# Attention's products with v once per four tiles of queries, 512 columns wide

## The chip, the cores and the metric

One core of one Trainium2 chip runs the whole program. The metric is device microseconds (us) for one execution, lower is better. The core has five engines with instruction streams of their own, which wait for each other through semaphores: TensorE (PE; its weight loads are listed as PEld), VectorE (DVE), ScalarE (ACT), GpSimd (POOL) and SyncE (SP), which issues most DMAs.

## The reference, cut to what matters

The program computes a first block (convolution, pooling, differential attention, a mixture of experts) and then a second block of two layers. The change is in the attention of those two layers. With 1024 tokens, four heads, and blocks of 128 queries, each head computes, without a causal mask:

```
s = einsum('bqhd,bkhd->bhqk', qn, k_nope) + einsum('bqhr,bkr->bhqk', qr, k_r)
prob = softmax(s * scale, axis=-1)
o = einsum('bhqk,bkhd->bqhd', prob, v)        # v: 1024 x 128 for a head
y_mla = o.reshape(B, S, 512) * silu(gate_a)
h = h + concat([y_mla, y_gla], -1) @ w_out
```

## The kernel before

The 1024 queries are eight tiles of 128, and four heads make 32 tiles of queries a layer. A hand-written software pipeline runs over steps g = 0 to 33 (`STEPS`). Each engine has its own copy of the loop, in its own fixed order; nothing is reordered.

At step g TensorE first makes the scores of tile g against all 1024 keys: ten matmuls of 512 columns (L1928 to L1932), of which the float32 operands are split into an upper and a lower part of a shorter type. Then it does the "fills" of that step: a projection piece for the next head (kind "p", steps 0 to 23, eight pieces j = 0 to 7 a head; j = 2 and 3 are the rope pieces) and, at some steps, a product with v (kind "v"). Last it transposes the probabilities of tile g - 1, eight blocks of 128x128 (L1947).

VectorE at step g normalises the probabilities of tile g - 1 (L2526, L2527), reduces the scores of tile g to the row maximum (L2530, L2531), moves the fills out of PSUM (L2491 the lower part of a projection piece, L2455 to L2500 the rope pieces, L2503 the product with v, multiplied by the gate), and writes the lower half of the split of the transposed tile (L2544, two halves). ScalarE at step g computes the exponential of tile g with its row sum (L1449), the upper part of a projection piece (L1425), and the upper half of the split of the transposed tile (L1463), which VectorE's lower half reads. At steps 4 and 12 ScalarE also rounds weights for a later head (`up_hi`, L1408), and POOL makes their lower half. In steps 26 to 33 ScalarE and VectorE round the output weights as well.

The transposed, split probabilities lie in two buffers, `PTa` and `PTb`, each for two tiles of queries: `[P, 2, KD, 2 * P]`, upper and lower half, eight blocks of keys, 256 columns of queries. A product with v takes one buffer: for each of eight blocks of keys three matmuls (upper x upper, upper x lower, lower x upper), in all 24, each with 256 moving columns, summed in one PSUM bank. `accumulate_split` (its matmuls are L105, L106 and L107) is used for every split product in the program. Product G needs tiles 2G and 2G + 1 and stands at step 2G + 3, so at the odd steps 3 to 33, and two PSUM banks serve all the fills in turn (`bank(f % 2)`).

After the last product ScalarE and VectorE split the mixed activations (`mix_hi`, L1437, and `mix_lo`, L2515), and TensorE multiplies them with the output weights, tile by tile; VectorE adds each result to H (L2557). SP loads the output weights in two halves. The second half lands where `PTa` lies, and its load waits for product 14 of the 16 of a layer; the loads of the residual H stand behind it in SP's queue.

Of the kernel before, what the change touches and what calls it, by code (L numbers as in the profile page):

```python
# [7 lines left out]
F32R = mybir.dt.float32r  # L8
I32 = mybir.dt.int32
U32 = mybir.dt.uint32  # L10
ALU = mybir.AluOpType
# [4 lines left out]
P = 128  # L16
S = 1024
D = 1024
NT = S // P
KD = D // P  # L20
HALF = 512
# [89 lines left out]
def program(nc, A, out):  # L111
    ctx = ExitStack()
    with ctx:
# [6 lines left out]
        def sems(name, n):  # L120
# [6 lines left out]
        MIX = sb("MIX", [P, KD, S])  # L127
# [7 lines left out]
        HTr = nc.alloc_sbuf_tensor_at("HT_hi", [P, KD, S], F32R, offset=big + row)  # L135
# [18 lines left out]
                 nc.alloc_sbuf_tensor_at("UQb_hi", [P, 3, 2 * P], F32R, offset=X_at + 4 * 5 * S)]  # L154
        uq_lo = [nc.alloc_sbuf_tensor_at("UQa_lo", [P, 3, 2 * P], F32R, offset=WF_at + 4 * 2048),
                 nc.alloc_sbuf_tensor_at("UQb_lo", [P, 3, 2 * P], F32R, offset=WF_at)]
        PTr = [nc.alloc_sbuf_tensor_at("PTa", [P, 2, KD, 2 * P], F32R, offset=WT_at + 4 * 4 * S),
               nc.alloc_sbuf_tensor_at("PTb", [P, 2, KD, 2 * P], F32R, offset=X_at + 4 * 6 * S)]

        w1_hi = [(nc.alloc_sbuf_tensor_at("W1a_hi", [P, 4, HALF], F32R, offset=X_at + 4 * 8 * S),  # L160
                  nc.alloc_sbuf_tensor_at("W1d_hi", [P, 4, HALF], F32R, offset=X_at)), None]
# [33 lines left out]
        def bank(b, n=HALF, at=0):  # L195
            return ps[:, b, at:at + n]
# [183 lines left out]
        FILLS = [("p", 0, j) for j in range(8)]  # L380
        STEPS = 4 * NT + 2
        for g in range(STEPS):
            if g // NT + 1 < 4 and g < 4 * NT:
                FILLS.append(("p", g // NT + 1, g % NT))
            if g >= 3 and g % 2 == 1:
                FILLS.append(("v", (g - 3) // 2, 0))
        NF = len(FILLS)
        FI = {f: i for i, f in enumerate(FILLS)}

# [295 lines left out]
        def _(sp):  # L685
# [109 lines left out]
            def layer(L):  # L795
# [37 lines left out]
                    up_weights(h)  # L833
                sp.wait_ge(f_ready, L * NF + FI[("p", 3, 7)] + 1)
                sp.dma_start(WT[:, 0, :, :], A["w_out_2"][ds(L, 1), :, 0:HALF].rearrange("a (k p) c -> p (a k) c", p=P)).then_inc(wo_w[0], 16)
                sp.wait_ge(f_ready, L * NF + FI[("v", 14, 0)] + 1)
                sp.dma_start(WT[:, 1, :, :], A["w_out_2"][ds(L, 1), :, HALF:D].rearrange("a (k p) c -> p (a k) c", p=P)).then_inc(wo_w[1], 16)
                sp.wait_ge(a_s, L * 4 * NT + 4 * NT)
                for half in range(2):
# [215 lines left out]
        def _(act):  # L1055
# [221 lines left out]
            def layer(L):  # L1277
# [166 lines left out]
                for g in range(STEPS):  # L1444
                    if g < 4 * NT:
                        act.wait_ge(a_neg, L * 4 * NT + g + 1)
                        if g >= 2:
                            act.wait_ge(a_t[1], L * 4 * NT + g - 1)
                        act.activation(xn[:, g % 2, :], psf[:, (2 + 2 * (g % 2)) * HALF:(4 + 2 * (g % 2)) * HALF], ACT.Exp, scale=MLA_SCALE,  # L1449
                                       bias=sm[:, g % 2, 1:2], accum_out=sm[:, g % 2, 2:3]).then_inc(a_e, 1)  # L1450
                    if g < 3 * NT:
                        fill(f)
                        f += 1
                    if g >= 3 and g % 2 == 1:
                        f += 1
                    if 1 <= g <= 4 * NT:
                        q = g - 1
                        G = q // 2
                        if G >= 2 and q % 2 == 0:
                            act.wait_ge(f_ready, L * NF + FI[("v", G - 2, 0)] + 1)  # L1460
                        for i in range(2):
                            act.wait_ge(a_t[i], L * 4 * NT + q + 1)
                            act.activation(PTr[G % 2][:, 0, 4 * i:4 * i + 4, (q % 2) * P:(q % 2 + 1) * P], quads(6 + i), ACT.Copy).then_inc(pt_hi, 1)  # L1463
                    if g in (4, 12):
                        up_hi(g // 8 + 2)
                    if g >= STEPS - KD:
                        weights_hi(0, g - (STEPS - KD))

                fv = FI[("v", 4 * NT // 2 - 1, 0)]
                act.wait_ge(f_evac[fv % 2], fill_evac(L, fv))  # L1470
                act.wait_ge(f_ready, L * NF + NF)
                for t in range(3):
# [37 lines left out]
        def _(pe):  # L1510
# [246 lines left out]
            def layer(L):  # L1757
# [121 lines left out]
                def fill(f):  # L1879
                    kind, h, j = FILLS[f]  # L1880
                    pe.wait_ge(f_evac[f % 2], L * (NF // 2) + f // 2 + 1)
                    o = bank(f % 2)
                    if kind == "p":
                        s, hs = h % 2, slice((j % 2) * HALF, (j % 2 + 1) * HALF)
                        if j == 0:
                            pe.wait_ge(uql_ready, C_DONE + L * 4 + h + 1)
                            pe.wait_ge(uw[s], L * 128 + 64 * (h // 2) + 64)
                        if j < 4:
                            cs = slice((j // 2) * P, (j // 2 + 1) * P)
                            mm = accumulate_split(pe, o, [(uq_hi[s][:, k, cs], uq_lo[s][:, k, cs], cq_hi[:, k, hs], cq_lo[:, k, hs]) for k in range(3)])  # L1890
                        elif j < 6:
                            mm = accumulate(pe, o, [(ukv[s][:, k, 0:P], c_kv[k][:, hs]) for k in range(2)])
                        else:
                            for t in range(4):
                                ts = slice((4 * (j % 2) + t) * P, (4 * (j % 2) + t + 1) * P)
                                mm = accumulate(pe, bank(f % 2, P, t * P), [(c_kv[k][:, ts], ukv[s][:, k, P:2 * P]) for k in range(2)])
                    else:
                        G = h
                        hd = G // 4
                        for i in range(2):  # L1900
                            pe.wait_ge(a_tev[i], L * 4 * NT + 2 * G + 2)
                            fv = FI[("p", hd, 6 + i)]
                            if fv % 2 != f % 2:
                                pe.wait_ge(f_evac[fv % 2], fill_evac(L, fv))
                        s = 4 * (hd % 2)
                        mm = accumulate_split(pe, bank(f % 2, 2 * P), [(HTr[:, s + 3, k * P:(k + 1) * P], Hlo[:, s + 1, k * P:(k + 1) * P], PTr[G % 2][:, 0, k, :], PTr[G % 2][:, 1, k, :])
                                                                       for k in range(KD)])
                    mm.then_inc(f_ready, 1)
                pe.wait_ge(l_c, L * 2 + 2)
# [5 lines left out]
                for g in range(STEPS):  # L1915
                    if g < 4 * NT:
                        h, b, s = g // NT, g % NT, 4 * (g // NT % 2)
                        if b == 0:
                            for j in (4, 5):
                                fv = FI[("p", h, j)]  # L1920
                                pe.wait_ge(f_evac[fv % 2], fill_evac(L, fv))
                        if g >= 2:
                            pe.wait_ge(a_e, L * 4 * NT + g - 1)
                        for half in range(2):
                            hs = slice(half * HALF, (half + 1) * HALF)
                            qs = slice(b * P, (b + 1) * P)
                            o = bank(2 + 2 * (g % 2) + half)
                            pe.matmul(o, HTr[:, s, qs], HTr[:, s + 2, hs], start=True, stop=False)  # L1928
                            pe.matmul(o, HTr[:, s, qs], Hlo[:, s + 2, hs], start=False, stop=False)  # L1929
                            pe.matmul(o, Hlo[:, s, qs], HTr[:, s + 2, hs], start=False, stop=False)  # L1930
                            pe.matmul(o, HTr[:, s + 1, qs], kr_hi[:, hs], start=False, stop=False)  # L1931
                            mm = pe.matmul(o, HTr[:, s + 1, qs], kr_lo[:, hs], start=False, stop=True)  # L1932
                        mm.then_inc(a_s, 1)
                    if g < 3 * NT:
                        fill(f)
                        f += 1
                    if g >= 3 and g % 2 == 1:
                        fill(f)
                        f += 1
                    if 1 <= g <= 4 * NT:  # L1940
                        q = g - 1
                        pe.wait_ge(a_p, L * 4 * NT + q + 1)
                        for half in range(2):
                            if q >= 1:
                                pe.wait_ge(a_tev[half], L * 4 * NT + q)
                            for k in range(4):
                                tp = pe.transpose(bank(6 + half, P, k * P), xn[:, q % 2, (4 * half + k) * P:(4 * half + k + 1) * P], ident[:, :])  # L1947
                            tp.then_inc(a_t[half], 1)
# [33 lines left out]
        def _(dve):  # L1982
# [387 lines left out]
            def layer(L):  # L2370
# [113 lines left out]
                def fill(f):  # L2484
# [14 lines left out]
                        hc.link(dve.tensor_copy(HTr[0:64, s, hs], rot))  # L2499
                        o = dve.tensor_tensor(HTr[64:P, s, hs], rot, HTr[0:64, s, hs].bitcast(F32), ALU.subtract)  # L2500
                    else:
                        mm = MIX[:, h // 4, (h % 4) * 2 * P:(h % 4 + 1) * 2 * P]
                        o = dve.tensor_tensor(mm, bank(f % 2, 2 * P), mm, ALU.mult)  # L2503
                    o.then_inc(f_evac[f % 2], 1)

                def weights_lo(i, k):
# [15 lines left out]
                for g in range(STEPS):  # L2522
# [9 lines left out]
                    if g < 3 * NT:  # L2532
                        fill(f)
                        f += 1
                    if g >= 3 and g % 2 == 1:
                        fill(f)
                        f += 1
                    if 1 <= g <= 4 * NT:
# [73 lines left out]
```

## Time and profile before

| | |
|---|---|
| median of 3 runs | 2466.77 us (2462.74 to 2467.83) |
| the profiled execution, its own time | 2459.57 us |
| its span, first to last instruction | 2457.8 us |
| mean granted TensorE clock | 0.974 of full speed |
| TensorE busy | 92% of the span, 11196 matmuls |
| VectorE, ScalarE, POOL busy | 57%, 46%, 19% |

A busy TensorE is one with a matmul in its pipeline; consecutive matmuls overlap, so the duration of one is longer than the distance between the starts of two. The granted clock has two levels, 1.2 and 2.4 GHz; the profile gives it as a share of the higher one. The attention of the two layers lies at about 1298 to 1510 us and 2045 to 2258 us of the span.

### The profile page before, as it was taken

The page shows a single profiled execution, that of the slowest core. Times are in us where ns is not written, and L with a number is a line of the kernel's source. Part 1 is how long each engine was busy: PE and PEld are TensorE (multiplying, and loading weights), DVE is VectorE, ACT ScalarE, POOL GpSimd, SP SyncE. Part 2 cuts the span into 40 slices and gives each one's busy share as a digit, 9 for nine tenths or more (in the row PEclk, how much of TensorE's full clock was granted, in tenths as well). Part 3 has the DMA queues.
Part 4 walks back from the last instruction along what each step waited for, and adds up shares of the span by engine and source line. Part 5 has one row for each costly group of instructions (what it writes and reads, how often), then busy time and mean ns, then how long its engine had stood idle before and what let it go on. Part 6 is the DMA issues. An engine that isn't in the chain of part 4 may idle for free.

```text
span 2457.8 us, 30109 instructions
## 1 busy us (share of the span) xinstructions
PE 2262.9 (92%) x11196; PEld 1782.8 (73%) x11196; DVE 1404.4 (57%) x2157; ACT 1127.7 (46%) x1768; POOL 454.8 (19%) x492
## 2 busy tenths in 40 slices
PE   8998797988999975999999998999999999997998
PEld 5777565864777754778877886887777877886886
DVE  4578367336777756467327775355367327775363
ACT  5222377224666645666444434245566443435142
POOL 1047344111222213211220000001211220000000
PEclk9999999999999996999999999999999999999999
DMA  6210110125999875111110013113111110013012
GB/s 201 99 35 1 69 69 1 20 95 190 390 391 385 335 269 203 35 35 35 46 37 22 1 35 137 35 52 105 43 27 35 35 45 22 12 35 137 35 52 95
DMA packets 148397, 239.56 MB, mean 97 GB/s; under 512 B 45232, under 2 KB 101808, under 8 KB 136368
## 3 DMA queue, kind: packets, MB, share of 16 engines
q1 hardware_dynamic: 138304, 221.07, 25.6%
q0 software_dynamic: 8928, 16.80, 1.8%
q8 instruction: 82, 1.34, 0.2%
q14 instruction: 43, 0.35, 0.0%
q10 hardware_dynamic: 1040, 0.00, 0.0%
HBM read 212.13 MB, written 41.42 MB: 103 GB/s over the span
## 4 chain that ended last, share of the span: by engine, by line
PE 49%; DVE 6%; ACT 5%; issue 2%; POOL 1%; DMA 0%; POOLq 0%; ACTq 0%; DVEq 0%
PE ps L105 12%; PE ps L107 12%; PE ps L106 12%; PE ps L95 4%; PE ps L1947 2%; PE ps L512 1%; PE ps L1928 1%; PE ps L1929 1%; PE ps L1930 1%; PE ps L1931 1%; PE ps L1932 1%; DVE sm L2530 1%; PE ps L1824 1%; DVE PTb L2544 1%; DVE xn L2527 1%
## 5 line engine op out<-in xcount | busy, mean ns | idle before, releaser
L107 PE MATMUL ps<-HT_hi,WF_lo 128*128 128x512 f32 x800 | 314.4, 393 | 0.0
L105 PE MATMUL ps<-HT_hi,WU_hi 128*128 128x512 f32 x704 | 285.0, 405 | 18.6 <-POOL WF_lo L997 6.4
L106 PE MATMUL ps<-H_lo,WU_hi 128*128 128x512 f32 x704 | 276.3, 392 | 0.0
L106 PE MATMUL ps<-WT_lo,HT_hi 128*128 128x512 f32 x704 | 276.1, 392 | 0.0
L105 PE MATMUL ps<-W_hi,HT_hi 128*128 128x512 f32 x512 | 202.6, 396 | 8.8 <-DVE MIX_lo L2515 5.9
L107 PE MATMUL ps<-W_hi,MIX_lo 128*128 128x512 f32 x512 | 200.9, 392 | 0.0
L997 POOL TENSOR_TENSOR WF_lo<-WF,WU_hi 128x1024 fp32r<-128x1024 f32 x42 | 110.1, 2621 | 466.4 <-ACT WU_hi L1260 466.4
L107 PEld LDWEIGHTS ps<-HT_hi,WF_lo 128*128 128x128 f32 x800 | 151.8, 190 | 32.6
L1449 ACT ACTIVATE xn<-ps,sm 128x1024 f32<-128x1024 f32 x64 | 71.4, 1116 | 223.8 <-DVE sm L2531 223.8
L105 PEld LDWEIGHTS ps<-HT_hi,WU_hi 128*128 128x128 f32 x704 | 133.6, 190 | 52.4 <-POOL WF_lo L997 8.8
L106 PEld LDWEIGHTS ps<-H_lo,WU_hi 128*128 128x128 f32 x704 | 133.8, 190 | 29.6 <-issue 2.9
L106 PEld LDWEIGHTS ps<-WT_lo,HT_hi 128*128 128x128 f32 x704 | 133.4, 189 | 27.1 <-issue 0.5
L505 POOL TENSOR_SCALAR ss<-ss 128x1 f32<-128x1 f32 x56 | 11.3, 202 | 727.0 <-ACT ps L481 510.7
L481 ACT ACTIVATE ps<-H 128x1024 f32<-128x1024 f32 x32 | 32.9, 1028 | 196.4 <-DVE H L2557 128.6
L1714 PE MATMUL ps<-WT,MIX 128*128 128x512 f32 x248 | 114.6, 606 | 4.7 <-DVE MIX L2268 4.7
L105 PEld LDWEIGHTS ps<-W_hi,HT_hi 128*128 128x128 f32 x512 | 97.0, 189 | 29.6 <-issue 6.4
L107 PEld LDWEIGHTS ps<-W_hi,MIX_lo 128*128 128x128 f32 x512 | 96.9, 189 | 20.6
L512 PE MATMUL ps<-ident,xn 128*128 128x128 f32 x384 | 58.5, 302 | 47.4 <-ACT xn L499 31.1
L512 PEld LDWEIGHTS ps<-ident,xn 128*128 128x128 f32 x384 | 50.1, 156 | 59.1 <-ACT xn L499 34.9
L1714 PEld LDWEIGHTS ps<-WT,MIX 128*128 128x128 f32 x248 | 47.8, 194 | 53.6 <-issue 46.2
L2286 DVE TENSOR_TENSOR MIX_lo<-MIX,WK_hi 128x1024 fp32r<-128x1024 f32 x62 | 73.2, 1222 | 19.1 <-ACT WK_hi L1216 19.1
L2028 DVE SCALAR_TENSOR_TENSOR H<-H,vec 128x1024 f32<-128x1024 f32 x60 | 82.1, 1368 | 1.5
(463 smaller groups left out, 5594.8 us busy)
## 6 DMA issues: line engine op xcount, KB each, us to landing
WT<-in_w_gate SPq DMA_DIRECT2D x31, 1024.0 KB, 7.4
WT<-in_w_up SPq DMA_DIRECT2D x31, 1024.0 KB, 10.1
MIX<-in_w_down SPq DMA_DIRECT2D x31, 1024.0 KB, 10.0
WF<-in_w_in SPq DMA_DIRECT2D x48, 512.0 KB, 3.8
WT<-in_w_out SPq DMA_DIRECT2D x6, 2048.0 KB, 7.9
H<-in_x SPq DMA_DIRECT2D x16, 512.0 KB, 8.0
h_dram<-H SPq DMA_DIRECT2D x16, 512.0 KB, 3.0
H<-h_dram SPq DMA_DIRECT2D x16, 512.0 KB, 10.5
```

The source lines that it names most:

```text
L95: mm = pe.matmul(o, l, r, start=(i == 0), stop=(i == last))
L105: pe.matmul(o, lh, rh, start=(i == 0), stop=False)
L106: pe.matmul(o, lh, rl, start=False, stop=False)
L107: mm = pe.matmul(o, ll, rh, start=False, stop=(i == last))
L481: act.activation(xn[:, t % 2, :] if squares is None else squares, H[:, t, :], ACT.Square, accum_out=ss[:, t:t + 1]).then_inc(n_ss, 1)
L512: tp = pe.transpose(bank(2 + 2 * (t % 2) + c // 4, P, (c % 4) * P), xn[:, 1 if edge else t % 2, c * P:(c + 1) * P], ident[:, :])
L997: pool.tensor_tensor(WFr[:, w, :, 0:n], WF[:, w, :, 0:n], wu_hi[:, w, :, 0:n].bitcast(F32), ALU.subtract).then_inc(ul_ready, 1)
L1449: act.activation(xn[:, g % 2, :], psf[:, (2 + 2 * (g % 2)) * HALF:(4 + 2 * (g % 2)) * HALF], ACT.Exp, scale=MLA_SCALE, bias=sm[:, g % 2, 1 ...
L1714: pe.matmul(to, hgT[:, p, k, :], wgu[:, p, :, k, :], start=(k == 0), stop=False)
L1947: tp = pe.transpose(bank(6 + half, P, k * P), xn[:, q % 2, (4 * half + k) * P:(4 * half + k + 1) * P], ident[:, :])
L2028: o = dve.scalar_tensor_tensor(out=y_cv[:, c, :], in0=uu, scalar=w, in1=y_cv[:, c, :], op0=ALU.mult, op1=ALU.add)
L2286: ins = dve.tensor_tensor(wd_lo[:, p, k, :], wd[:, p, k, :], wd_hi[:, k, :].bitcast(F32), ALU.subtract)
```

## The change

One buffer object `PT` now spans both stretches of memory, which lie 10 * S elements apart, and a helper `turned` gives a view of four tiles of queries: 512 columns in two pieces of 256. A product with v is made once per four tiles, with 24 matmuls of 512 columns, into a whole PSUM bank, and VectorE multiplies 512 columns by the gate at once. There are eight products a layer instead of 16, at steps 5, 9, ... 33 instead of 3, 5, ... 33. Product G needs tiles 4G to 4G + 3. SP's load of the second half of the output weights waits for the last product, and ScalarE's wait before it overwrites a buffer is adapted.

```
-        PTr = [nc.alloc_sbuf_tensor_at("PTa", [P, 2, KD, 2 * P], F32R, offset=WT_at + 4 * 4 * S),
-               nc.alloc_sbuf_tensor_at("PTb", [P, 2, KD, 2 * P], F32R, offset=X_at + 4 * 6 * S)]
+        PT_all = nc.alloc_sbuf_tensor_at("PT", [P, 14 * S], F32R, offset=WT_at + 4 * 4 * S)
+        PTr = [PT_all[:, at:at + 4 * S].rearrange("p (r k q) -> p r k q", r=2, k=KD) for at in (0, 10 * S)]
+        def turned(r, k):
+            at = (r * KD + k) * 2 * P
+            return bass.AP(PT_all, at, [[14 * S, P], [10 * S, 2], [1, 2 * P]])
...
-            if g >= 3 and g % 2 == 1:
-                FILLS.append(("v", (g - 3) // 2, 0))
+            if g >= 5 and g % 4 == 1:
+                FILLS.append(("v", (g - 5) // 4, 0))
...
-                sp.wait_ge(f_ready, L * NF + FI[("v", 14, 0)] + 1)
+                sp.wait_ge(f_ready, L * NF + FI[("v", NT - 1, 0)] + 1)
                 sp.dma_start(WT[:, 1, :, :], A["w_out_2"][ds(L, 1), :, HALF:D].rearrange("a (k p) c -> p (a k) c", p=P)).then_inc(wo_w[1], 16)
...
-                        if G >= 2 and q % 2 == 0:
-                            act.wait_ge(f_ready, L * NF + FI[("v", G - 2, 0)] + 1)
+                        if q >= 4 and q % 4 == 0:
+                            act.wait_ge(f_ready, L * NF + FI[("v", q // 4 - 1, 0)] + 1)
...
-                        hd = G // 4
+                        hd = G // 2
                         for i in range(2):
-                            pe.wait_ge(a_tev[i], L * 4 * NT + 2 * G + 2)
+                            pe.wait_ge(a_tev[i], L * 4 * NT + 4 * G + 4)
...
-                        mm = accumulate_split(pe, bank(f % 2, 2 * P), [(HTr[:, s + 3, k * P:(k + 1) * P], Hlo[:, s + 1, k * P:(k + 1) * P], PTr[G % 2][:, 0, k, :], PTr[G % 2][:, 1, k, :])
+                        mm = accumulate_split(pe, bank(f % 2), [(HTr[:, s + 3, k * P:(k + 1) * P], Hlo[:, s + 1, k * P:(k + 1) * P], turned(0, k), turned(1, k))
...
-                        mm = MIX[:, h // 4, (h % 4) * 2 * P:(h % 4 + 1) * 2 * P]
-                        o = dve.tensor_tensor(mm, bank(f % 2, 2 * P), mm, ALU.mult)
+                        mm = MIX[:, h // 2, (h % 2) * HALF:(h % 2 + 1) * HALF]
+                        o = dve.tensor_tensor(mm, bank(f % 2), mm, ALU.mult)
```

The condition `g >= 3 and g % 2 == 1` is replaced in the same way in the loops of TensorE, VectorE and ScalarE.

## Rows read from the trace of the kernel before

**Rows 1.** The page: busy time by engine, and the chain by engine and line.
```profile
PE 2262.9 (92%) x11196; PEld 1782.8 (73%) x11196; DVE 1404.4 (57%) x2157; ACT 1127.7 (46%) x1768; POOL 454.8 (19%) x492
...
PE 49%; DVE 6%; ACT 5%; issue 2%; POOL 1%; DMA 0%; POOLq 0%; ACTq 0%; DVEq 0%
```

**Rows 2.** Busy time by stretch: us, busy and instructions of each engine, clock, DMA.
```profile
1298.40:1453.50 155.10, 154.17 (x918) 131.43 (x917) 114.99 (x197) 63.30 (x115) 4.08 (x3) 1.00 0.05 13
...
1453.50:1502.10 48.60, 39.00 (x243) 32.76 (x241) 35.08 (x64) 21.71 (x40) 0.00 (x0) 1.00 0.14 48
...
2045.10:2200.20 155.10, 154.14 (x918) 131.43 (x917) 115.20 (x197) 63.03 (x114) 4.54 (x3) 1.00 0.05 12
```

**Rows 3.** VectorE in order of time, first layer: start us, us, line, operation, idle before.
```profile
1311.64 1.22 DVE L2530 TENSOR_REDUCE sm<-ps 128x1 f32<-128x1024 f32 x1
...
1318.45 1.22 DVE L2530 TENSOR_REDUCE sm<-ps 128x1 f32<-128x1024 f32 x1
...
1325.59 1.22 DVE L2530 TENSOR_REDUCE sm<-ps 128x1 f32<-128x1024 f32 x1
...
1330.82 2.18 DVE L2527 TENSOR_SCALAR xn<-xn,sm 128x1024 f32<-128x1024 f32 x1
...
1332.92 1.21 DVE L2530 TENSOR_REDUCE sm<-ps 128x1 f32<-128x1024 f32 x1
...
1339.14 1.22 DVE L2530 TENSOR_REDUCE sm<-ps 128x1 f32<-128x1024 f32 x1
...
1345.04 1.22 DVE L2530 TENSOR_REDUCE sm<-ps 128x1 f32<-128x1024 f32 x1
...
1357.15 1.22 DVE L2530 TENSOR_REDUCE sm<-ps 128x1 f32<-128x1024 f32 x1
...
1364.14 1.22 DVE L2530 TENSOR_REDUCE sm<-ps 128x1 f32<-128x1024 f32 x1
...
1472.92 1.22 DVE L2530 TENSOR_REDUCE sm<-ps 128x1 f32<-128x1024 f32 x1
```

**Rows 4.** The three engines in order of time around step 25.
```profile
1459.31 1.29 DVE L2544 TENSOR_TENSOR PTb<-ps,PTb 128x512 fp32r<-128x512 f32 x2 [1.76 <-ACT PTb L1463]
...
1460.75 0.36 PE L105 MATMUL ps<-PTb,HT_hi 128*128 128x256 f32 x1 [1.07 <-DVE PTb L2544]
...
1461.37 1.22 DVE L2530 TENSOR_REDUCE sm<-ps 128x1 f32<-128x1024 f32 x1
...
1463.70 0.49 PE L1947 MATMUL ps<-ident,xn 128*128 128x128 f32 x3
...
1464.39 1.09 ACT L1463 ACTIVATE PTa<-ps 128x512 fp32r<-128x512 f32 x2 [0.38 <-PE ps L1947]
...
1465.02 1.29 DVE L2544 TENSOR_TENSOR PTa<-ps,PTa 128x512 fp32r<-128x512 f32 x2 [0.70 <-ACT PTa L1463]
...
1467.09 1.22 DVE L2530 TENSOR_REDUCE sm<-ps 128x1 f32<-128x1024 f32 x1
```

**Rows 5.** TensorE in order of time, step 8: matmuls of 512 columns.
```profile
1350.64 0.39 PE L105 MATMUL ps<-CQ_hi,UQa_hi 128*128 128x512 f32 x1
...
1352.69 0.71 PE L1947 MATMUL ps<-ident,xn 128*128 128x128 f32 x5
```

**Rows 6.** TensorE and ScalarE in order of time behind the last step.
```profile
1504.98 0.55 PE L105 MATMUL ps<-PTb,HT_hi 128*128 128x256 f32 x1 [1.67 <-DVE PTb L2544]
...
1510.02 0.41 PE L107 MATMUL ps<-PTb,H_lo 128*128 128x256 f32 x1
...
1513.94 0.40 PE L107 MATMUL ps<-W_hi,MIX_lo 128*128 128x512 f32 x1
...
1510.93 3.90 ACT L1437 ACTIVATE HT_hi<-MIX 128x1024 fp32r<-128x1024 f32 x4 [5.90 <-DVE MIX L2503]
```

**Rows 7.** The page: DMA issues, KB each, median us from issue to landing.
```profile
WT<-in_w_out SPq DMA_DIRECT2D x6, 2048.0 KB, 7.9
H<-h_dram SPq DMA_DIRECT2D x16, 512.0 KB, 10.5
```

More of the change, by code:

```diff
@@ L156, in program @@
                  nc.alloc_sbuf_tensor_at("UQb_lo", [P, 3, 2 * P], F32R, offset=WF_at)]
-        PTr = [nc.alloc_sbuf_tensor_at("PTa", [P, 2, KD, 2 * P], F32R, offset=WT_at + 4 * 4 * S),
-               nc.alloc_sbuf_tensor_at("PTb", [P, 2, KD, 2 * P], F32R, offset=X_at + 4 * 6 * S)]
+        PT_all = nc.alloc_sbuf_tensor_at("PT", [P, 14 * S], F32R, offset=WT_at + 4 * 4 * S)
+        PTr = [PT_all[:, at:at + 4 * S].rearrange("p (r k q) -> p r k q", r=2, k=KD) for at in (0, 10 * S)]
+        assert X_at + 4 * 6 * S == WT_at + 4 * 14 * S
+        def turned(r, k):
+            at = (r * KD + k) * 2 * P
+            return bass.AP(PT_all, at, [[14 * S, P], [10 * S, 2], [1, 2 * P]])
         w1_hi = [(nc.alloc_sbuf_tensor_at("W1a_hi", [P, 4, HALF], F32R, offset=X_at + 4 * 8 * S),
@@ L1453, in layer @@
                         f += 1
-                    if g >= 3 and g % 2 == 1:
+                    if g >= 5 and g % 4 == 1:
                         f += 1
@@ L1467, in layer @@
                         weights_hi(0, g - (STEPS - KD))
-                fv = FI[("v", 4 * NT // 2 - 1, 0)]
+                fv = FI[("v", NT - 1, 0)]
                 act.wait_ge(f_evac[fv % 2], fill_evac(L, fv))
@@ L1936, in layer @@
                         f += 1
-                    if g >= 3 and g % 2 == 1:
+                    if g >= 5 and g % 4 == 1:
                         fill(f)
@@ L2534, in layer @@
                         f += 1
-                    if g >= 3 and g % 2 == 1:
+                    if g >= 5 and g % 4 == 1:
                         fill(f)
```

## Prediction

> **What bounds the kernel now.** I read four views. The page names TensorE [rows 1], and that holds over the program as a whole; whether it holds where the change is had to be asked there. So, second, the busy time by stretch: through heads 0 to 2 TensorE is busy for 154.2 of 155.1 us, through head 3 only for 39.0 of 48.6, both at the full granted clock, and the second layer's attention repeats the first [rows 2]. Third, the starts of the row-maximum reductions, one a step, which cut the attention into steps [rows 3]. A step without a product of v takes 5.90 us (step 6), with a rope fill 6.81 (step 2), in head 3 5.83 (step 26); with a narrow product 7.14 (step 3, rope), 6.22 (step 5), 6.99 (step 9), 5.72 (step 25). The plain 5.83 of head 3 can't be TensorE's, which has only ten products of scores and eight transposes there. It is a ring of VectorE and ScalarE: reduction, exponential, upper halves of the transposed tile (L1463), lower halves (L2544), normalisation, next reduction. So in heads 0 to 2 two limits lie almost on each other, TensorE's work and this ring; in head 3 only the ring is left.
>
> Fourth, the order in time of the three engines around one product of v [rows 4]. In step 25 the lower halves of the tile before end at 1460.60 (1459.31 + 1.29). The product begins 0.15 later, at 1460.75; its 24 matmuls hold TensorE until the transposes of the next tile start at 1463.70, so 2.95; ScalarE begins their upper halves at 1464.39, VectorE the lower ones at 1465.02, and these end at 1466.31. From lower halves to lower halves that is 5.71 us, all in one chain: halves, product, transposes, halves. The product stands in front of the transposes in TensorE's order, and it can't start before the halves of its last tile. It is hidden only because the ring takes as long.
>
> **The change, part by part.** *Matmuls.* Per layer 16 products of 24 matmuls, 256 columns wide, become 8 of 24, 512 wide. The narrow ones start 2.95/24 = 0.123 us apart. Of 512 columns in the same stretch nine take 2.05 us (1350.64 to 1352.69), 0.228 each [rows 5]. A wide product is 24 x 0.228 = 5.47 us, against 5.90 for two narrow ones. TensorE saves 0.43 a pair, and one of two starts.
>
> The moving operand now comes in two pieces of 256 columns that lie apart, which the trace doesn't show. Below, it costs nothing (0.228); above, each piece counts as a narrow matmul (0.246, 5.90 a product). I take 0.228, since the next row has the same type and the same width, and keep 0.43 a product for the range.
>
> *Where they stand.* A product now comes only at steps 5, 9, ... 33, still right behind the last tile it needs, and still before that step's transposes. By the chain above such a step takes 5.71 - 2.95 + 5.47 = 8.23 us from halves to halves. No ring of 5.8 to 5.9 hides that. Behind it wait the transposes on TensorE, behind these ScalarE's upper halves, and VectorE's lower halves, normalisation and next reduction in their written order.
>
> Step by step, in one layer, now to after: steps 9 and 17: 6.99 to 8.23, +1.24 each; 21: 6.22 to 8.23, +2.01; 25: 5.72 to 8.23, +2.51; 29: 5.83 to 8.23, +2.40. At steps 5 and 13 the normalisation ahead of the reduction takes 2.18 us at 1330.82 in place of 0.75 at its usual place (reduction 1461.37 begins 0.77 after the halves' end; 1332.92 follows a normalisation of 2.18) [rows 3, 4]; that lies within the product's time, so that 1.43 is hidden: 6.22 to 6.80, +0.58 each. Steps that lose a product: 3, 11, 19 from 7.14 to 6.81 and 7, 15, 23 from 6.22 to 5.90, together -1.95; 27 and 31 stay at 5.83. Rows stand for head 0 and the start of head 1; the others repeat them, the odd case being step 23 at 6.35, which would give back 0.1 more. Sum: 2 x 1.24 + 2.01 + 2.51 + 2.40 + 2 x 0.58 - 1.95 = **+8.6 us a layer**. If the two pieces cost their upper bound, seven products add 3.0 to it.
>
> *The tail.* The last product has no step behind it: the sum that ends attention is queued behind it. It now has four tiles' work instead of two. In the trace it already runs at the low clock: from 1504.98 to 1510.02 its matmuls start 0.219 apart, against 0.123, and after an idle gap of some 3 us, at 1513.94, the third matmul of the output product, 512 wide, takes 0.40 as at the full clock [rows 6]. So the 1.2 GHz spell that begins there lasts between 5.3 and 8.4 us from the product's start; I take 6.8. A wide matmul at the low level I put at 0.438, twice 0.219: 15.5 of them fit in the spell, the other 8.5 take 1.9, in all 8.7 us against 5.25 now, **+3.5**. Were it at full clock throughout: 5.5, +0.2; at the low one: 10.5, +5.3. The multiplication by the gate behind it doubles its columns; a 512-wide operation of VectorE takes half of 1.29 [rows 4], so I take +0.27, with ScalarE's first rounding of the mix behind it. (The other seven such multiplications come in VectorE's wait for ScalarE.)
>
> *Weights and residual behind the last product.* SP holds the second half of the output weights until the last product but one; now it waits for the last, and the loads of H are behind that wait. The weights land 7.9 us after issue and the H tiles 10.5 [rows 7]. ScalarE's first reader comes after four roundings of 3.90 in all, so it will stall for some 3 us; behind it stands the rounding for tile 4, which TensorE needs only after the gap of 3 us and four output products of 24 x 0.228 = 5.5 each. The first H tile is added behind the first of these, 8.5 us after the end, and that addition frees a bank that is needed one product, 5.5, later. I cost both at nothing; without that cover 3 us a layer. ScalarE's wait before it rewrites the shared buffer is satisfied before the transposes that it waits for anyway: nothing. Everything outside attention keeps its work and its order.
>
> Sum: 2 x (8.6 + 3.5 + 0.27) = 24.7 us. The profiled execution took 2459.57, so it would be 2484.3; the median of the runs shown is 2466.77, 0.3% above it, and on that basis the time is **2491**.
>
> **Rivals.** *TensorE is the bound, and the change gives back its share (faster).* For it speaks the 99.4% of [rows 2]. Then each pair saves 0.43 + 0.15, 16 pairs 9 us: 2457. Against it: the plain step at 5.90 and 5.83, with less TensorE work in it than that. The same sign comes if wide matmuls cost much less than I think: to make up 12.4 a layer each of its eight products would have to be 1.5 shorter, 0.164 a matmul; the nine at 0.228 speak against it. The Trainium skill, "TensorE: Matmul & The Clock Gate", section "Back-to-back issue gap", gives about 131 ns for a sustained 512-wide matmul in a stream of weight loads; an estimate by that page would be 3.1 us a wide product and a time below 2460. The trace disagrees, with 228 ns in just such a stream. Chance 0.06.
>
> *The wide product is hidden after all (about the same).* If TensorE could begin it earlier than the halves of the fourth tile, or the ring had room that the step lengths don't show, the steps would keep their 6.2, and only the tail would pay: 2 x 3.7 less 2 x 1.95, 2 x 1.8 = +3.6: 2470. For it: in head 3 every narrow one is hidden completely. Against it: its place in the chain of [rows 4]. Chance 0.05.
>
> *The clock falls in head 3 too (slower still).* Between products TensorE now has three steps with nothing but scores and transposes. Head 3 without its four narrow products is (39.0 - 4 x 2.95) / 48.6 = 56% busy, where the trace shows 80% with them at the full clock; the fall at the tail comes after steps 32 and 33, with eight transposes in all [rows 2, 6]. 56% is nearer to 80%, so I leave it out of the sum. If it falls, the product of step 29 takes up to 4.8 more, the last one 1.8 more, slower scores about 1: some 7 a layer, 2505. The Trainium skill, same page, section "HAM oscillation", says that repeated waits between bursts of matmuls can put the clock back at each burst; the trace bears that out at the tail, and for head 3 no row tells. Chance 0.14.
>
> **How the numbers follow.** My forecast has 0.75. Its own range: 2 x (7.0 to 8.6 + 3.0) for the steps and 2 x (0.5 to 5.6) for the tail give +15 to +34, 2482 to 2501. With the clock's case on one side and some us by which executions differ (2459.57 profiled, 2466.77 the median), 2476 to 2502 leaves out about 2 in 10. What can be told from no change is about 0.2%, 5 us. Faster has 0.06, within 0.2% 0.05, slower 0.89.
>
> **What would show it.** Right: reductions 8.2 us apart at steps 9, 17, 21, 25 and 29, 5.8 to 5.9 at plain ones; TensorE idle before the wide products and busy less in heads 0 to 2; attention longer by 8 to 9 us up to the last product; that product 8 to 9 us long. Wrong: steps that hold a wide product at 6 to 7 us, wide matmuls far from 0.228, or a granted clock below 1.0 inside head 3. Output products that wait for H or the weights would show a cover that I misjudged.

## The result, and the profile after

| | before | after |
|---|---|---|
| median of the runs | 2466.22 us (4 runs) | 2490.70 us (4 runs, 2485.78 to 2491.60) |
| profiled execution, its own time | 2459.57 | 2491.60 |
| its span | 2457.8 | 2489.8 |
| mean granted TensorE clock | 0.974 | 0.966 |

The change makes the kernel slower: ratio 1.0104, 95% interval 1.0089 to 1.0118, or 24.5 us between the medians. The forecast was 24.7 us.

The page of the kernel after has 384 matmuls fewer and a chain with less TensorE and more VectorE in it than [rows 1]:

```profile
PE 2272.6 (91%) x10812; PEld 1770.6 (71%) x10812; DVE 1403.4 (56%) x2141; ACT 1129.0 (45%) x1768; POOL 460.3 (18%) x492
...
PE 44%; DVE 10%; ACT 6%; issue 2%; POOL 1%; DMA 0%; POOLq 0%; DVEq 0%; ACTq 0%
```

By stretch (columns as in [rows 2]), heads 0 to 2 and then head 3 with the tail, first layer; the 155.1 us of the first reach here only to 1.1 us before the reduction that opens step 23, where in [rows 2] they reach to 2.6 us before that of step 24:

```profile
1302.00:1457.10 155.10, 148.10 (x753) 119.14 (x753) 112.35 (x187) 61.33 (x111) 4.11 (x3) 1.00 0.04 9
1457.10:1515.00 57.90, 42.85 (x217) 34.47 (x215) 36.70 (x66) 23.43 (x43) 0.00 (x0) 0.93 0.11 37
```

In the first stretch TensorE now is busy for 148.1 of 155.1 us, where it had 154.2. The view of its waits has one line for this stretch (what waited, what it waited for, us in total, times, longest):

```profile
PE ps L1953 <- DVE xn L2533: 6.7, 6, 1.7
```

That is VectorE's normalisation, which its transposes need. Before, these waits came to 0.7 us. TensorE has less to do and the steps have become longer, so its total isn't what sets them. But the six waits lie in steps 3, 4, 11, 12, 19 and 20. Through steps 5 to 10, with two wide products, the view lists no wait of TensorE. Step 9, the lower halves on VectorE and the start of the product on TensorE:

```profile
1358.88 1.28 DVE L2550 TENSOR_TENSOR PT<-ps,PT 128x512 fp32r<-128x512 f32 x2
...
1360.45 0.39 PE L105 MATMUL ps<-PT,HT_hi 128*128 128x512 f32 x1
```

The product begins 0.29 us after the halves' end (1360.16), straight behind the projection piece, and without idle time before it. In step 25 below, where TensorE does wait for the halves, it is 0.26. So in the steps of heads 0 to 2 that hold a product, TensorE's own work and the ring still lie within about 0.1 us of each other.

VectorE in order of time shows which steps became longer. These are the reductions that open steps 5 to 10, to be read beside [rows 3]:

```profile
1336.24 1.21 DVE L2536 TENSOR_REDUCE sm<-ps 128x1 f32<-128x1024 f32 x1
...
1343.25 1.22 DVE L2536 TENSOR_REDUCE sm<-ps 128x1 f32<-128x1024 f32 x1
...
1349.14 1.22 DVE L2536 TENSOR_REDUCE sm<-ps 128x1 f32<-128x1024 f32 x1
...
1355.03 1.22 DVE L2536 TENSOR_REDUCE sm<-ps 128x1 f32<-128x1024 f32 x1
...
1360.93 1.22 DVE L2536 TENSOR_REDUCE sm<-ps 128x1 f32<-128x1024 f32 x1
...
1369.29 1.22 DVE L2536 TENSOR_REDUCE sm<-ps 128x1 f32<-128x1024 f32 x1
```

Step 5 takes 7.01 us (6.22 before), step 7, which lost its product, 5.89, step 9 8.36 (6.99). From the first reduction to that of step 31 a layer takes 205.0 us (1304.68 to 1509.68) against 195.2 (1301.04 to 1496.24), 9.8 more; the second layer also 9.8.

The three engines around step 25, to be read beside [rows 4]:

```profile
1467.83 0.68 DVE L2550 TENSOR_TENSOR PT<-ps,PT 128x512 fp32r<-128x512 f32 x1
...
1468.77 0.47 PE L105 MATMUL ps<-PT,HT_hi 128*128 128x512 f32 x1 [1.16 <-DVE PT L2550]
...
1469.29 1.22 DVE L2536 TENSOR_REDUCE sm<-ps 128x1 f32<-128x1024 f32 x1
...
1474.34 1.04 PE L1953 MATMUL ps<-ident,xn 128*128 128x128 f32 x8
...
1474.54 0.69 DVE L2509 TENSOR_TENSOR MIX<-ps,MIX 128x512 f32<-128x512 f32 x1 [3.85 <-PE ps L107]
...
1475.04 1.09 ACT L1469 ACTIVATE PT<-ps 128x512 fp32r<-128x512 f32 x2 [3.11 <-PE ps L1953]
...
1475.67 1.29 DVE L2550 TENSOR_TENSOR PT<-ps,PT 128x512 fp32r<-128x512 f32 x2 [0.44 <-ACT PT L1469]
...
1477.73 1.22 DVE L2536 TENSOR_REDUCE sm<-ps 128x1 f32<-128x1024 f32 x1
```

The lower halves end at 1468.51 (1467.83 + 0.68), the product begins at 1468.77, the transposes at 1474.34, ScalarE's upper halves at 1475.04, VectorE's lower ones at 1475.67, and they end at 1476.96: 8.45 us from halves to halves, 5.57 of it between the product's start and the transposes. The multiplication by the gate at 1474.54 lies in time in which VectorE waits for ScalarE anyway.

The tail, TensorE first, then VectorE and ScalarE, to be read beside [rows 6]:

```profile
1509.82 1.75 PE L1953 MATMUL ps<-ident,xn 128*128 128x128 f32 x8 [2.43 <-DVE xn L2533]
...
1515.65 1.97 PE L1953 MATMUL ps<-ident,xn 128*128 128x128 f32 x8 [4.07 <-DVE xn L2533]
...
1519.22 0.76 PE L105 MATMUL ps<-PT,HT_hi 128*128 128x512 f32 x1 [1.61 <-DVE PT L2550]
...
1523.20 0.63 PE L105 MATMUL ps<-PT,HT_hi 128*128 128x512 f32 x1
...
1523.92 0.40 PE L107 MATMUL ps<-PT,H_lo 128*128 128x512 f32 x1
...
1526.68 0.39 PE L107 MATMUL ps<-PT,H_lo 128*128 128x512 f32 x1
...
1527.10 0.69 DVE L2509 TENSOR_TENSOR MIX<-ps,MIX 128x512 f32<-128x512 f32 x1 [7.54 <-PE ps L107]
...
1537.71 0.69 DVE L2563 TENSOR_TENSOR H<-ps,H 128x512 f32<-128x512 f32 x1 [5.30 <-PE ps L107]
...
1534.91 0.63 ACT L1438 ACTIVATE W_hi<-WT 128x512 fp32r<-128x512 f32 x1 [3.19 <-DMA WT<-in_w_out]
```

The low clock starts before the last product: the transposes of step 31, at 1509.82, already take 1.75 us. The last product begins at 1519.22 with matmuls of 0.63, at 1.2 GHz, and changes to 0.40 at 1523.9; the multiplication by the gate starts at 1527.10, 7.88 after the product, where it was 5.50 (1504.98 to 1510.48). Ahead of it the transposes of step 32 take 1.97 us at the low clock (1.09 before), and from the last reduction to the product it is 9.54 in place of 8.74. ScalarE stalls for 3.19 us for the output weights, as expected. The addition of H at 1537.71 waits for TensorE, not for a DMA; from the gate to that addition 10.61 us pass, 10.35 before.

The profiled executions differ by 32.0 us, the medians by 24.5. Of the 32.0, attention up to the first addition has 26.6 (13.24 and 13.40 in the two layers). 3.6 lie ahead of the first attention step and 1.7 in other parts that the change doesn't touch; in the eleven traces, whose code is the same up to there, the first attention step starts at anything from 1301.0 to 1309.1 us.

### The profile page after: what moved, and what is told of

Its sections match the earlier page's. It is cut to its first block, busy times and chain, and to the rows that moved or that the text cites. A ratio compares the mean times of both kernels' runs of the same rounds, so it can differ in the third digit from the quotient of the medians.

```text
span 2489.8 us, 29279 instructions
## 1 busy us (share of the span) xinstructions
PE 2272.6 (91%) x10812; PEld 1770.6 (71%) x10812; DVE 1403.4 (56%) x2141; ACT 1129.0 (45%) x1768; POOL 460.3 (18%) x492
## 4 chain that ended last, share of the span: by engine, by line
PE 44%; DVE 10%; ACT 6%; issue 2%; POOL 1%; DMA 0%; POOLq 0%; DVEq 0%; ACTq 0%
PE ps L105 12%; PE ps L107 12%; PE ps L106 12%; PE ps L95 3%; DVE PT L2550 2%; DVE sm L2536 2%; DVE xn L2533 1%; PE ps L1953 1%; PE ps L518 1%; ACT xn L1455 1%; PE ps L1830 1%; DVE H_lo L2321 1%; ACT X L1305 1%; POOL WF_lo L1003 1%; ACT PT L1469 0%
## 5 line engine op out<-in xcount | busy, mean ns | idle before, releaser
L1953 PE MATMUL ps<-ident,xn 128*128 128x128 f32 x512 | 72.2, 287 | 43.1 <-DVE xn L2533 42.7
L1953 PEld LDWEIGHTS ps<-ident,xn 128*128 128x128 f32 x512 | 60.3, 146 | 61.0 <-DVE xn L2533 58.1
L518 PE MATMUL ps<-ident,xn 128*128 128x128 f32 x384 | 58.4, 302 | 46.8 <-ACT xn L505 31.6
L2550 DVE TENSOR_TENSOR PT<-ps,PT 128x512 fp32r<-128x512 f32 x128 | 82.4, 684 | 31.4 <-ACT PT L1469 31.0
L518 PEld LDWEIGHTS ps<-ident,xn 128*128 128x128 f32 x384 | 50.1, 156 | 58.7 <-ACT xn L505 35.5
```

The source lines that it names most:

```text
L518: tp = pe.transpose(bank(2 + 2 * (t % 2) + c // 4, P, (c % 4) * P), xn[:, 1 if edge else t % 2, c * P:(c + 1) * P], ident[:, :])
L2550: dve.tensor_tensor(to[:, 1, :, :], quads(6 + i), to[:, 0, :, :].bitcast(F32), ALU.subtract).then_inc(a_tev[i], 1)
```

## The experiments

The theory: a product of v stands between the lower halves of its last tile and the transposes of the next one, so what it takes beyond some 3 us lengthens its step, whatever TensorE's total. Rivals: the wide matmuls or their split operand are the cost; VectorE's wait for the product is; TensorE's total work is; and for the tail, the amount of work or the late loads instead of the clock.

"Attention" is the time from the first reduction to the start of the last multiplication by the gate, in the first layer; the second agrees within 1.1 us. Ratios are to the kernel before, timed beside each. e1 to e5 and e7 are edits of the changed kernel; e6, e8 and e9 of the one before.

| kernel | median us | ratio (95% interval) | attention us |
|---|---|---|---|
| before | 2466.22 | 1 | 209.4 |
| after | 2490.70 | 1.0104 (1.0089 to 1.0118) | 222.4 |
| e1, two narrow products in one step | 2498.73 | 1.0121 (1.0103 to 1.0139) | 223.6 |
| e2, gate behind the halves | 2495.71 | 1.0127 (1.0112 to 1.0143) | 225.5 |
| e3, one product spread over two steps | 2485.39 | 1.0082 (1.0069 to 1.0096) | 219.1 |
| e4, constant matmuls at the tail | 2494.19 | 1.0111 (1.0096 to 1.0127) | 222.9 |
| e5, half of these | 2486.65 | 1.0087 (1.0074 to 1.0100) | 219.5 |
| e6, the same on the kernel before | 2458.77 | 0.9977 (0.9968 to 0.9986) | 207.1 |
| e7, more TensorE work in plain steps | 2500.25 | 1.0146 (1.0131 to 1.0160) | 228.6 |
| e8, the same on the kernel before | 2482.87 | 1.0071 (1.0056 to 1.0086) | 217.0 |
| e9, e6 and ten more behind the last product | 2455.16 | 0.9955 (0.9942 to 0.9968) | 207.1 |

**e1: the width undone, the place kept.**

```
-                        mm = accumulate_split(pe, bank(f % 2), [(HTr[:, s + 3, k * P:(k + 1) * P], Hlo[:, s + 1, k * P:(k + 1) * P], turned(0, k), turned(1, k))
-                                                                       for k in range(KD)])
+                        for n in range(2):
+                            mm = accumulate_split(pe, bank(f % 2, 2 * P, n * 2 * P), [(HTr[:, s + 3, k * P:(k + 1) * P], Hlo[:, s + 1, k * P:(k + 1) * P], PTr[n][:, 0, k, :], PTr[n][:, 1, k, :])
+                                                                                      for k in range(KD)])
```

> The place of the product (steps 5, 9, ... 33) is kept, its width is undone: two products of 24 matmuls, 256 columns each, one after the other. Theory (the product's length lies in the chain from the halves of one tile to the halves of the next): a step with a product gets longer by 2 x 2.95 - 5.46 = 0.44 us, seven such steps and the tail make some 3.5 a layer, 7 over both: about 2497 against 2491 with the change. Rival (wide matmuls, or their moving operand in two pieces, are what costs): the time falls back towards that of the kernel before, below 2475.

The reductions that open and close step 25, VectorE:

```profile
1475.06 1.22 DVE L2537 TENSOR_REDUCE sm<-ps 128x1 f32<-128x1024 f32 x1
...
1483.95 1.22 DVE L2537 TENSOR_REDUCE sm<-ps 128x1 f32<-128x1024 f32 x1
```

8.89 us against 8.44, and 8.60 to 8.70 in steps 9, 17 and 21 against 8.33 to 8.43: each step gets 0.26 to 0.45 longer. The exception is step 29, 8.59 against 8.63. Both ends of this come from when the product starts. In step 25 of e1 it starts 0.52 us behind the halves, after a spell of low clock in step 24, where the change has 0.26; in step 29 it starts 0.15 behind them, where the change has 0.56. The two narrow products by themselves take 5.76 and 5.82 us up to the transposes in these steps, against 5.57 and 5.46 for the wide one. The median is 8 us higher, but the two intervals overlap. The steps of a layer sum to 1.8 us more, not the 3.1 that seven times 0.44 would be, and the tail up to the gate came out 0.6 cheaper in the first layer; the step lengths carry the verdict. Width and the split operand are not the cost. Per product the wide form is even the cheaper one.

**e2: the multiplication by the gate behind the lower halves.** In VectorE's loop `fill(f)` of kind "v" is written after the two operations of L2550, and nothing else is changed.

> VectorE's multiplication by the gate, which waits for the product, is moved behind its lower halves. Theory (the transposes stand behind the product in TensorE's order, so the halves are late anyhow): no change, 2491 within 3, steps with a product stay at 8.3 to 8.4. Rival (it is VectorE's wait for the product, ahead of the halves, that stretches the step): steps with a product at about 6, 7 x 2.4 less a layer, about 2458.

Reduction of step 25, multiplication, reduction of step 26, VectorE:

```profile
1469.72 1.22 DVE L2536 TENSOR_REDUCE sm<-ps 128x1 f32<-128x1024 f32 x1
...
1477.35 0.68 DVE L2509 TENSOR_TENSOR MIX<-ps,MIX 128x512 f32<-128x512 f32 x1
...
1478.81 1.22 DVE L2536 TENSOR_REDUCE sm<-ps 128x1 f32<-128x1024 f32 x1
```

Step 25 takes 9.09 us, 0.65 more, and attention 3.1 more. The rival falls: steps don't come down to 6. But "no change" was wrong too. Ahead of the halves the multiplication lay in VectorE's wait for ScalarE and cost nothing; behind them its 0.68 stands between the halves and the normalisation, in the ring. Step 10 gives back 0.6 of it (6.82 for 7.42).

**e3: the product of step 29 spread over two steps.** Tiles 28 and 29 are written where head 2's operands lay, so that twelve matmuls can stand ahead of the transposes of step 30 and twelve ahead of those of step 31.

```
+        PT_far = nc.alloc_sbuf_tensor_at("PT_far", [P, 28 * S], F32R, offset=big + row)
...
                     if g >= 5 and g % 4 == 1:
-                        fill(f)
+                        if g != 29:
+                            fill(f)
                         f += 1
+                    if g in (30, 31):
+                        fill(f - 1, range(4 * (g - 30), 4 * (g - 30) + 4))
```

> The product of step 29 is cut in two, twelve matmuls ahead of the transposes of step 30 and twelve ahead of those of step 31; tiles 28 to 31 get buffers that nothing else reads at that time, so that nothing waits for it. The same matmuls, the same width. Theory: each part of 2.73 fits under the ring, so step 29 falls from 8.6 to 5.8 and steps 30 and 31 stay at 5.8: 2.8 less a layer, 5.6 in all, about 2485. Rival (the sum of TensorE's work or the wide matmuls themselves cost the time): no change, 2491.

Reductions of steps 29, 30 and 31 on VectorE and the lower halves of step 30, then on TensorE the first of the twelve matmuls of step 30 and the transposes behind them:

```profile
1493.97 1.22 DVE L2557 TENSOR_REDUCE sm<-ps 128x1 f32<-128x1024 f32 x1
...
1499.80 1.22 DVE L2557 TENSOR_REDUCE sm<-ps 128x1 f32<-128x1024 f32 x1
...
1505.64 1.22 DVE L2557 TENSOR_REDUCE sm<-ps 128x1 f32<-128x1024 f32 x1
...
1497.14 1.29 DVE L2574 TENSOR_TENSOR PT_far<-ps,PT_far 128x512 fp32r<-128x512 f32 x2 [1.76 <-ACT PT_far L1482]
...
1497.34 0.39 PE L1927 MATMUL ps<-PT,HT_hi 128*128 128x512 f32 x1
...
1500.07 1.03 PE L1974 MATMUL ps<-ident,xn 128*128 128x128 f32 x8
```

Step 29 takes 5.83, step 30 5.84, with twelve wide matmuls (2.73 us) ahead of its transposes. The same 24 matmuls in two other places cost nothing, where they cost 2.8 before. Attention falls by 3.3 us a layer (219.1 and 219.2), the median by 5.3 us; the two intervals still overlap a little, and the step lengths carry the verdict. So it is not the amount of work that costs in step 29, but that all of it stands in one place of the chain. e3 changes two things about that place at once: the pieces are half as long, and they no longer wait for the halves of the step. The first begins at 1497.34, before these end (1498.43). Which of the two would have sufficed no run shows; behind the halves a piece of 2.73 would still be shorter than the narrow product of 2.95 that [rows 4] show hidden. And e3 tries step 29 alone, in head 3, where TensorE has no projection piece.

**e4 and e5: constant matmuls in steps 32 and 33**, 24 and 14 of them in e4, 12 and 7 in e5.

```
                         mm.then_inc(a_s, 1)
+                    else:
+                        pe.wait_ge(a_e, L * 4 * NT + g - 1)
+                        for _ in range(24 if g == 4 * NT else 14):
+                            pe.matmul(bank(2 + 2 * (g % 2), P), ident[:, :], ones[:, :], start=True, stop=True)
```

> In steps 32 and 33 TensorE gets small matmuls of constants into free banks (24 and 14 of 128 columns), which keep it busy while it waits for VectorE. Theory (the low clock at the tail costs about 2.2 in the last product and 0.8 in the transposes ahead of it): the last product 5.5 to 5.7 us, 3 less a layer, about 2485. Rival (the tail's cost is the amount of work and the late loads, not the clock): no change, 2491.

TensorE, the two groups of constant matmuls in e4, each a pair of instructions:

```profile
1509.38 6.45 PE L1943 MATMUL ps<-ones,ident 128*128 128x128 f32 x48
...
1516.54 3.29 PE L1943 MATMUL ps<-ones,ident 128*128 128x128 f32 x28
```

They took 6.45 and 3.29 us, more than the idle time, and the last product began 12.0 us after the last reduction in place of 9.5. It did run at full clock, 5.75 from its start to the gate against 7.88, and the two effects cancel: the expected 2485 did not come. The dose was too large, so with half of it:

> Half the constant matmuls of the last experiment (12 in step 32, 7 in step 33), because the 24 and 14 took 6.5 and 3.3 us and so held up the transposes and the last product by 2.4 us. They now take some 2.6 to 3.5 and 1.5 us in idle times of 4.1 and 1.6. Theory (the low clock costs 2.1 in the last product, which took 5.75 from its start to the multiplication in the last experiment against 7.88, and 0.8 in the transposes): 2.9 less a layer, about 2485. Rival (the clock is not what the tail costs, or the idle time has no room for it): 2491 or more.

TensorE's constant matmuls and the start of the last product, then VectorE's multiplication by the gate, in e5:

```profile
1511.58 4.01 PE L1943 MATMUL ps<-ones,ident 128*128 128x128 f32 x24
...
1516.94 1.73 PE L1943 MATMUL ps<-ones,ident 128*128 128x128 f32 x14
...
1518.88 0.47 PE L105 MATMUL ps<-PT,HT_hi 128*128 128x512 f32 x1 [0.21 <-DVE PT L2554]
...
1524.61 0.69 DVE L2513 TENSOR_TENSOR MIX<-ps,MIX 128x512 f32<-128x512 f32 x1 [5.39 <-PE ps L107]
```

4.01 and 1.73 us now, the product 5.73 us up to the gate. From the last reduction to the gate 14.57 us pass against 17.42: 2.85 in this layer and 3.02 in the other, of the 2.9 expected. By these rows 5.9 us are gained; the median fell by 4.1, and its interval overlaps that of the change. The rows price the clock at the tail.

**e6 and e9: the same on the kernel before**, in e9 with ten more matmuls of the constants right behind the last product.

> The kernel before, narrow products at steps 3, 5, ... 33, with the same 12 and 7 constant matmuls in steps 32 and 33. Theory: its last product runs at the full clock, 2.95 in place of 5.25, 2.3 less a layer, 4.6 in all, about 2461 against 2466. Rival (the low clock comes back whatever the idle time is filled with): 2466.

TensorE's first and last matmul of the last narrow product, and VectorE's multiplication, in e6:

```profile
1506.02 0.36 PE L105 MATMUL ps<-PTb,HT_hi 128*128 128x256 f32 x1
...
1508.85 0.28 PE L107 MATMUL ps<-PTb,H_lo 128*128 128x256 f32 x1
...
1509.17 0.42 DVE L2507 TENSOR_TENSOR MIX<-ps,MIX 128x256 f32<-128x256 f32 x1 [2.69 <-PE ps L107]
```

The product takes 2.95 us where it took 5.25; from the last reduction to the gate 11.88 in place of 14.24. The kernel is 5.4 us faster than the one before, at 0.9977.

> The kernel before with the 12 and 7 constant matmuls of steps 32 and 33, and ten more right behind the last product, in the 3.2 us in which TensorE waits for the split of the mix. Theory: they fit in that wait at the full clock (20 passes, 2.2 us) and keep the first output product, some of whose matmuls went at 1.2 GHz in the second layer of the last experiment, at 2.4 GHz: 0 to 1.5 a layer, 2456 to 2459 against 2459. Rival (they hold up the first output product, or the clock falls there for another reason): 2459 or more.

The ten matmuls (20 instructions) in e9 and the first matmul of the output product, on TensorE:

```profile
1509.89 2.40 PE L1955 MATMUL ps<-ones,ident 128*128 128x128 f32 x20
...
1513.01 0.47 PE L105 MATMUL ps<-W_hi,HT_hi 128*128 128x512 f32 x1 [0.72 <-DVE MIX_lo L2521]
```

They fit into the wait, of which 0.72 us are left before the first output matmul. From the gate to the first addition of H it is 8.75 us in both layers of e9, against 10.35 and 10.32 before, and 8.74 and 11.60 in e6, whose second layer has its low spell there. By these rows 2 x (2.35 + 1.6) = 7.9 us are gained; measured are 10.8, at 0.9955 (0.9942 to 0.9968), which is a little more than expected; where the other 2.9 come from stays open. This is the fastest version found.

**e7 and e8: more TensorE work in plain steps.**

```
                         if g >= 2:
                             pe.wait_ge(a_e, L * 4 * NT + g - 1)
+                        if g < 3 * NT and g % 4 >= 2:
+                            for _ in range(4):
+                                pe.matmul(bank(2 + 2 * (g % 2), P), ident[:, :], ones[:, :], start=True, stop=True)
```

> The change, with four matmuls of constants (eight passes of 128 columns, some 0.85 us) ahead of the scores of steps 2, 3, 6, 7, 10, 11, 14, 15, 18, 19, 22 and 23, into a bank that the scores then overwrite: 10.2 us more work for TensorE a layer, 20.4 in all. Theory (with wide products plain steps are set by the ring of VectorE and ScalarE, and TensorE waits some 7 us a layer in heads 0 to 2): most of it disappears in these waits, 2491 to 2497. Rival (TensorE's total work sets the time): 2511.

> The same constant matmuls in the kernel before, whose TensorE is idle for 0.9 us a layer in heads 0 to 2. Theory (with narrow products at every other step TensorE's work and the ring take the same time there): most of the 20.4 us shows, 2478 to 2486 against 2466, so that the two kernels come within 5 to 15 us of each other. Rival (the ring alone sets both kernels): 2466 to 2470.

e8 shows 18.7 of the 20.4 us, 15.6 of them in the steps of attention: with narrow products heads 0 to 2 are at TensorE's limit. e7 shows 9.6, half, and more than the 0 to 6 expected, so that the two kernels end 17.4 us apart and not within 5 to 15. The plain steps 6, 7, 10, 11, 14, 15, 18 and 19 of e7 keep their length to 0.05 us, though they hold the added work. It comes out in the steps with a product, and 0.4 of it in step 2. Step 9 of e7: lower halves and reduction on VectorE, the start of the product on TensorE, and the reduction that opens step 10:

```profile
1357.29 1.28 DVE L2553 TENSOR_TENSOR PT<-ps,PT 128x512 fp32r<-128x512 f32 x2
...
1359.34 1.22 DVE L2539 TENSOR_REDUCE sm<-ps 128x1 f32<-128x1024 f32 x1
...
1359.48 0.39 PE L105 MATMUL ps<-PT,HT_hi 128*128 128x512 f32 x1
...
1369.18 1.23 DVE L2539 TENSOR_REDUCE sm<-ps 128x1 f32<-128x1024 f32 x1 [0.77 <-PE ps L1941]
```

The step takes 9.84 us against 8.36. TensorE, later by the work it was given, reaches the product 0.91 us behind the halves' end (1358.57), 0.62 more than in the change. Another 0.77 is the last row's wait: behind the product and the transposes stand the matmuls added to step 10 and then its scores, and the reduction now waits for these scores. The reductions behind all five wide products of heads 0 to 2 show this wait of 0.77, 3.9 us a layer; the later start shows only in steps 9 and 17, 1.2 a layer. In the change that wait is not there, but of the some 0.9 us that the added matmuls take, 0.77 show: the scores have about 0.1 us to spare. So in heads 0 to 2 the wide product loads two chains at once, the one through the halves and TensorE's own up to the next scores, and the theory, which has only the first, holds there in part.

## Why the prediction was right, point by point

*What bounds attention.* Right. The page's TensorE is the bound over the program and, with narrow products, in heads 0 to 2 (e8), but the ring and the product's place in it decide about this change, as e3 shows for step 29. In heads 0 to 2 TensorE's own chain up to the next scores is as long to within about 0.1 us (e7). One sign that the prediction named did not show there: TensorE is idle before the wide products of steps 25 and 33, not before those of heads 0 to 2; its waits came in steps without a product.

*The wide matmul.* Right: 5.57 us from the product's start to the transposes against 5.47; the operand in two pieces costs nothing that shows. e1 confirms that width itself saves.

*A step with a product, 8.23 from halves to halves.* Right in mechanism, 0.1 to 0.2 short: 8.36, 8.43, 8.33 and 8.44 in steps 9, 17, 21 and 25, 8.63 in 29 (0.4 short), and 7.01 and 6.90 for 6.80 in steps 5 and 13. In step 25 0.11 of that is a later start behind the halves and 0.10 the product. In step 29 the clock had fallen shortly before. The sum is 9.8 a layer for 8.6. Plain steps stayed at 5.83 to 5.90 and the stripped rope steps came to 6.81, as worked out.

*The tail.* Its sum was right, 3.5 for 3.8 a layer, its parts less so. The prediction let the low spell last 6.8 us from the start of the last product. It began earlier, in the transposes of step 31, and ended 4.7 us after that start, so the product grew by 2.4 for 3.5; the slow transposes of step 32 cost the other 0.8, which the sum didn't have. That the two errors almost cancel is luck. Attention up to the last product thus grew by 10.6 us, where 8 to 9 were named as the sign, and the product took 7.9 up to the gate and not 8 to 9. The longer multiplication and what follows it cost 0.26 for 0.27. That the low clock is behind it, e5 and e6 show.

*Weights and H at no cost.* Right: ScalarE stalled 3.19 us unseen, and no addition waited for a DMA.

*Rivals.* TensorE's share coming back and the hidden product are excluded by the step lengths. The clock did fall in head 3, in step 28, which the prediction left out of its sum and named as a sign of being wrong. It was a short spell that ended before the product of step 29; its price there is 0.2 to 0.3 us, not 7 (8.63 against 8.44 in step 25, and 8.30 in step 29 of e7, whose spell came a step earlier). The high end of the range stood for a case that half occurred.

The medians differ by 24.5 us for 24.7, while the parts measured in the profiled executions sum to 26.6: the closeness of the totals is partly luck within what executions differ by.

## What to carry to other kernels

Where two engines pass tiles round a ring, ask of every piece of filler work between which two links it stands; what it may take is the slack there, and two small pieces in two gaps can be free where one piece of the same or less total work isn't. Look also for a second chain that the piece lengthens: here the next step's scores had about 0.1 us to spare (e7). Halving the number of the products' instructions on the busiest engine gained nothing here, since it also halved the number of places among which the work is spread. And a wait at the end of a stage can be worth filling with matmuls of constants: e9 takes 11 us off the kernel before, provided they fit into the wait at the clock that they will get (e4).

## What the runs showed of the hardware

The granted clock fell to 1.2 GHz inside head 3 when its products were four steps apart. In the change the transposes of step 28 took 1.93 us where others take 1.04 to 1.09, and the mean granted clock of 1485 to 1500 us is 0.89 (columns as in [rows 2]), where head 3 had 1.00 there:

```profile
1489.53 1.93 PE L1953 MATMUL ps<-ident,xn 128*128 128x128 f32 x8 [2.44 <-DVE xn L2533]
...
1485.00:1500.00 15.00, 12.56 (x54) 10.19 (x53) 8.00 (x14) 6.60 (x12) 0.00 (x0) 0.89 0.00 0
```

The steps ahead of it hold scores and transposes alone. All seven traces with products four steps apart have such slow transposes (1.79 to 1.97 us) in steps 24 to 31 of the first layer, and all but e1 and e7 have some of 1.60 us or more there in the second; none of the four traces with narrow products at every second step has them in either layer.

Constant 128-column matmuls, whose result nobody reads, kept the clock up at the tail: from the start of the last narrow product to the gate the granted clock was 0.50 in the kernel before (1504.98 to 1510.48) and 1.00 in e6 (1506.02 to 1509.17). And a moving operand of two 256-column pieces 10 S elements apart streams at 0.227 us a matmul (1360.45 to 1365.90 for 24, step 9), like one in a single piece (0.228).
